# Transfer order, weight layout and one more pre-converted expert in a hybrid encoder block on eight cores

**Profiler page.** The page is one execution under the profiler, slowest core; times in us unless marked ns, Lnnn a source line. Parts: engine busy times, 40 slices in busy tenths (PEclk is TensorE's granted clock), DMA queues, the critical chain, the costliest instruction groups (busy, mean ns, idle before and its releaser), DMA issues.

```text
span 2105.0 us, 26902 instructions; the slowest of 8 cores (2053.5 to 2105.0 us)
## 1 busy us (share of the span) xinstructions
PE 1695.2 (81%) x8794; PEld 809.3 (38%) x8794; DVE 791.0 (38%) x1146; ACT 625.1 (30%) x968; POOL 757.9 (36%) x705
## 2 busy tenths in 40 slices
PE   1856799957868999235549999979988999958997
PEld 0423344434434444123224444434434444423333
DVE  2536544544374544133352222212211111225776
ACT  2301433244123333134332222212211111216665
POOL 2465411022662111031124354464553662712332
PEclk9978799989988999655569999989998888989999
DMA  9482159973741899885129999999999999974553
GB/s 200 99 147 48 41 100 156 158 218 114 117 75 41 151 163 165 162 254 174 31 62 256 247 288 271 277 281 279 285 281 266 270 286 259 246 139 150 185 180 131
DMA packets 175863, 381.76 MB, mean 181 GB/s; under 512 B 36048, under 2 KB 84048, under 8 KB 175696
## 3 DMA queue, kind: packets, MB, share of 16 engines
q1 hardware_dynamic: 108000, 276.60, 42.3%
q0 software_dynamic: 58512, 97.14, 30.5%
q10 hardware_dynamic: 9216, 6.30, 1.1%
HBM read 344.21 MB, written 114.29 MB: 218 GB/s over the span
## 4 chain that ended last, share of the span: by engine, by line
PE 51%; DMA 28%; issue 6%; DVE 5%; POOL 4%; ACT 3%; SPq 2%; ACTq 0%; POOLq 0%; DVEq 0%
PE ps L654 12%; PE ps L960 7%; DMA acc_scr<-xtC 6%; PE ps L938 6%; PE ps L943 6%; PE ps L987 6%; DMA stage<-w_exp_gate 4%; PE ps L795 3%; DMA stage<-w_exp_down 2%; DMA stage<-w_exp_up 2%; DMA xg<-h_scr,idxT 2%; DMA V<-v_scr 2%; PE ps L776 2%; DMA pt_scr<-pTs 2%; PE ps L865 2%
## 5 line engine op out<-in xcount | busy, mean ns | idle before, releaser
L654 PE MATMUL ps<-hT,WA 128*128 128x512 bf16 x1792 | 421.0, 390 | 24.0 <-DVE hT L1243 9.2
L411 POOL CAST we<-stage 128x2048 bf16<-128x2048 f32 x132 | 261.2, 1984 | 195.7 <-DMA stage<-w_exp_gate 98.6
L654 PEld LDWEIGHTS ps<-hT,WA 128*128 128x128 bf16 x1792 | 176.2, 100 | 234.4 <-issue 48.7
L938 PE MATMUL ps<-xgT,we 128*128 128x512 bf16 x1024 | 252.8, 392 | 1.1 <-DVE xgT L1550 1.1
L943 PE MATMUL ps<-xgT,we 128*128 128x512 bf16 x1024 | 251.6, 390 | 0.0
L960 PE MATMUL ps<-we,hidT 128*128 128x512 bf16 x1024 | 244.4, 398 | 4.1 <-DVE hidT L1559 3.5
L1559 DVE TENSOR_TENSOR hidT<-ps,sge 128x512 bf16<-128x512 f32 x128 | 88.5, 692 | 373.9 <-PE ps L943 373.9
L424 POOL TENSOR_SCALAR st<-st 128x1 f32<-128x1 f32 x64 | 14.2, 222 | 485.6 <-ACT h2t L1043 411.0
L1181 ACT ACTIVATE sge<-ps 128x512 f32<-128x512 f32 x128 | 76.4, 597 | 378.6 <-PE ps L938 370.0
L592 POOL DMA_INDIRECT acc_scr<-ye,idxT x64 | 101.2, 1581 | 214.9 <-DVE ye L1566 174.2
L938 PEld LDWEIGHTS ps<-xgT,we 128*128 128x128 bf16 x1024 | 102.5, 100 | 129.7 <-issue 32.7
(11 more groups left out here) (200 smaller groups left out, 2135.5 us busy)
## 6 DMA issues: line engine op xcount, KB each, us to landing
stage<-w_exp_gate SPq DMA_DIRECT2D x44, 1024.0 KB
stage<-w_exp_up SPq DMA_DIRECT2D x44, 1024.0 KB
stage<-w_exp_down SPq DMA_DIRECT2D x44, 1024.0 KB
we<-w SPq DMA_DIRECT2D x15, 2048.0 KB, 33.9
xtA<-x SPq DMA_DIRECT2D x32, 512.0 KB, 10.2
xtC<-x SPq DMA_DIRECT2D x32, 512.0 KB, 6.6
acc_scr<-xtC SPq DMA_DIRECT2D x32, 512.0 KB, 11.4
x<-acc_scr SPq DMA_DIRECT2D x32, 512.0 KB, 3.5
```

What stands on the lines that cost most here:

```text
L411: e.tensor_copy(out=WE[ex % 2][c // 4][:, 2 * (c % 4):2 * (c % 4) + 2, :], in_=stage[ch % NST][:]).then_inc(sem["wc"], 1)
L654: r = e.matmul(psf(bank), lhsT=W[:, k, c0:c0 + 128], rhs=hT[:, k, b * 512:(b + 1) * 512], start=(k == 0), stop=(k == 7))
L938: r = e.matmul(psf(2 + f % 2), lhsT=Wg[:, k, f * 128:(f + 1) * 128], rhs=xgT[sl][:, k, :], start=(k == 0), stop=(k == 7))
```

**Timings so far.**

| what | us |
|---|---|
| time, median of 3 runs | 2093.0 |
| lowest and highest run | 2089.05, 2188.61 |
| time of the profiled execution | 2106.98 |
| its span, slowest core (core 2) | 2105.0 |
| span of the other cores | 2053.5 to 2101.8 |
| TensorE busy (81% of the span) | 1695.2 |
| VectorE, GpSimd, ScalarE busy | 791.0, 757.9, 625.1 |
| software queue q0 (58512 packets, 97.14 MB) | 30.5% of 16 engines' span |
| hardware queue q1 (108000 packets, 276.60 MB) | 42.3% of 16 engines' span |
| on the chain that ended last | TensorE 51%, DMA 28%, issue 6% |

**Task.**

```python
h = rms_norm(x, norm1_g)
z = einsum("bsd,dk->bsk", h, w_in)                      # 1024 -> 3584
gates = sigmoid(z[..., 1536:] + b_gate)
y_conv = conformer_conv(z[..., :512], z[..., 512:1024], ...)   # GLU, 31 taps, LayerNorm, silu, 512 -> 1024
y_pool = multiscale_pool(z[..., 1024:1536], w_pool, pool_scale)
x = x + (gates[..., :1024] * y_conv + gates[..., 1024:] * y_pool) @ w_out
h = rms_norm(x, norm2_g)
aff = softmax(h @ w_router)                             # 16 experts
top_val, top_idx = top_k(aff per sequence and expert, 256)
x = x + scatter_add((silu(h[top_idx] @ w_gate) * (h[top_idx] @ w_up)) @ w_down * top_val)
g = sigmoid(rms_norm(x, norm3_g) @ w_pg + b_pg)
x = x + g * rms_norm(p @ w_ple, ple_norm_g)
out = rms_norm(x, final_g)
```

**Change tried.** The host now hands over w_in in 28 blocks of 128 columns and the other weights by partition, so that a weight load reads whole rows. SyncE issues the first four x tiles ahead of the constants. The loads of w_in are issued in four chunks and four gate blocks at set points, the gates and later weights each after a reload of V. CONV has six experts in place of five (18 matrices in place of 15), each matrix converted with max_dma_last_dim 1024 in place of 2048, at new points of mixing. p comes transposed from the host, is converted in DRAM during mixing and loaded once as pTall; its products are issued in halves from router step 4 on, and the rest later. The first four weight chunks of the expert behind a converted one are issued ahead of the converted weights; eight casts of expert 1 and the gathers of experts 0 and 1 have moved too.

```diff
-CONV = (2, 5, 8, 11, 14)
+CONV = (2, 4, 7, 9, 12, 14)
 DIRECT = tuple(ex for ex in range(16) if ex not in CONV)
 
 
+CHUNKS = [c + i for i in range(4) for c in (4, 0, 8)] + list(range(12, 28))
...
-    w_in = dram("w_in", [D, 3584], F32, "ExternalInput")
-    w_co = dram("w_conv_out", [512, D], F32, "ExternalInput")
-    w_pool = dram("w_pool", [4, 128, 256], F32, "ExternalInput")
-    w_out = dram("w_out", [D, D], F32, "ExternalInput")
-    w_router = dram("w_router", [D, NE], F32, "ExternalInput")
+    p_in = dram("p", [128, 32 * 256], F32, "ExternalInput")
+    w_in = dram("w_in", [28, 128, D], F32, "ExternalInput")
+    w_co = dram("w_conv_out", [128, 4 * D], F32, "ExternalInput")
+    w_pool = dram("w_pool", [128, 4 * 256], F32, "ExternalInput")
+    w_out = dram("w_out", [128, 8 * D], F32, "ExternalInput")
...
-    PTS = dram("pt_scr", [32, 128, 256], BF16, "Internal")
+    PTS = dram("pt_scr", [128, 32 * 256], BF16, "Internal")
...
-        e.dma_start(out=colpack[:], in_=colpack_d).then_inc(sem["su"], 16)
-        e.dma_start(out=g2b[:], in_=gains[1, :].partition_broadcast(128)).then_inc(sem["su"], 16)
-        e.dma_start(out=cbb[:], in_=conv_b_d[0, :].partition_broadcast(128)).then_inc(sem["su"], 16)
-
-        e.dma_start(out=ident_f[:], in_=ident_d).then_inc(sem["su"], 16)
-
         def load_a(n):
 
             e.dma_start(out=XT[n % NXT][:], in_=x[n * 128:(n + 1) * 128, :]).then_inc(sem["xld%d" % (n % NXT)], 16)
 
         for n in range(4):
             load_a(n)
+        e.dma_start(out=colpack[:], in_=colpack_d).then_inc(sem["su"], 16)
         for s in range(NSEQ):
             for n in range(16 * s + (4 if s == 0 else 8), 16 * s + 16):
                 if n >= 16 * s + NXT:
                     e.wait_ge(sem["hb"], n - NXT + 1)
                 load_a(n)
             if s == 0:
+                e.dma_start(out=cbb[:], in_=conv_b_d[0, :].partition_broadcast(128)).then_inc(sem["sf"], 16)
+                e.dma_start(out=ident_f[:], in_=ident_d).then_inc(sem["sf"], 16)
+                e.dma_start(out=g2b[:], in_=gains[1, :].partition_broadcast(128)).then_inc(sem["sf"], 16)
...
+        e.wait_ge(sem["ptc"], 16)
+        e.dma_start(out=pTall[:], in_=PTS).then_inc(sem["ept"], 16)
...
+        def load_w(ex, c12):
+            m, c = c12 // 4, c12 % 4
+            ch = 12 * ndirect(ex) + c12
+            if ch >= NST:
+                e.wait_ge(sem["wc"], ch - NST + 1)
+            e.dma_start(out=stage[ch % NST][:], in_=W32[m][ex, c * 256:(c + 1) * 256, :].rearrange("(k p) f -> p k f", p=128)).then_inc(sem["wl%d" % (ch % NST)], 16)
+
         for ex in range(NE):
             if ex in CONV:
+                for c12 in range(NST):
+                    load_w(ex + 1, c12)
                 if ex == CONV[0]:
                     e.wait_ge(sem["wcv"], 32 * 3 * len(CONV))
                 for m in range(3):
                     e.wait_ge(sem["eu" if m < 2 else "dn"], 8 * (ex - 1))
                     e.dma_start(out=WE[ex % 2][m][:], in_=W16[m][nconv(ex), :, :].rearrange("(k p) f -> p k f", p=128)).then_inc(sem["wb%d" % m], 16)
                 continue
-            for c12 in range(12):
-                m, c = c12 // 4, c12 % 4
-                ch = 12 * ndirect(ex) + c12
-                if ch >= NST:
-                    e.wait_ge(sem["wc"], ch - NST + 1)
-                e.dma_start(out=stage[ch % NST][:], in_=W32[m][ex, c * 256:(c + 1) * 256, :].rearrange("(k p) f -> p k f", p=128)).then_inc(sem["wl%d" % (ch % NST)], 16)
+            for c12 in range(NST if ex - 1 in CONV else 0, 12):
+                load_w(ex, c12)
...
+            if ex == 1 and c == 8:
+                e.wait_ge(sem["ee"], 32)
             e.tensor_copy(out=WE[ex % 2][c // 4][:, 2 * (c % 4):2 * (c % 4) + 2, :], in_=stage[ch % NST][:]).then_inc(sem["wc"], 1)
 
-        e.dma_start(out=ident_bf[:], in_=ident_d).then_inc(sem["sw"], 16)
-        e.dma_start(out=wr[:], in_=w_router.rearrange("(j p) e -> p j e", p=128)).then_inc(sem["sw"], 16)
-        e.dma_start(out=bmask[:], in_=rtab_d[:, R_ME:R_ME + 128]).then_inc(sem["sw"], 16)
-        for c0 in (512, 0, 1024):
-            e.dma_start(out=WA[:, :, c0:c0 + 128], in_=w_in[:, c0:c0 + 128].rearrange("(k p) c -> p k c", p=128)).then_inc(sem["wk0"], 16)
-        e.dma_start(out=TAPS, in_=taps_d).then_inc(sem["w48c"], 16)
-        for c0 in (640, 128, 1152):
-            e.dma_start(out=WA[:, :, c0:c0 + 384], in_=w_in[:, c0:c0 + 384].rearrange("(k p) c -> p k c", p=128)).then_inc(sem["wk1"], 16)
+        def load_chunk(i):
+
+            e.dma_start(out=WA[:, 3 * i:3 * i + 3, :, :].rearrange("p j k c -> p j (k c)"),
+                        in_=w_in[3 * i:3 * i + 3, :, :].rearrange("j p f -> p j f")).then_inc(sem["wk%d" % i], 16)
+
+        def load_gates(q):
+
+            e.dma_start(out=WA[:, 12 + 4 * q:16 + 4 * q, :, :].rearrange("p j k c -> p j (k c)"),
+                        in_=w_in[12 + 4 * q:16 + 4 * q, :, :].rearrange("j p f -> p j f")).then_inc(sem["wgt"], 16)
+
+        e.dma_start(out=ident_bf[:], in_=ident_d).then_inc(sem["sid"], 16)
+        load_chunk(0)
...
-                            max_dma_last_dim=2048).then_inc(sem["wcv"], 16)
+                            max_dma_last_dim=1024).then_inc(sem["wcv"], 16)
...
+        e.dma_start(out=wr[:].rearrange("p j e -> p (j e)"), in_=w_router).then_inc(sem["sw"], 16)
+        e.dma_start(out=bmask[:], in_=rtab_d[:, R_ME:R_ME + 128]).then_inc(sem["sw"], 16)
         for s in range(NSEQ):
             for n in range(16 * s + 4, 16 * s + 16):
                 root_a(n)
-            pool_block(s, 0, 0)
-            pool_block(s, 0, 1)
+                if n == 7:
+                    load_chunk(1)
+                if n == 11:
+                    e.dma_start(out=TAPS, in_=taps_d).then_inc(sem["w48c"], 16)
+                if n == 15:
+                    load_chunk(2)
+                    load_chunk(3)
+            for bb in range(4):
+                pool_block(s, 0, bb)
             if s == 0:
-                e.wait_ge(sem["v"], 4)
-                for k in range(8):
-                    e.dma_start(out=WA[:, k, 1536:3584], in_=w_in[k * 128:(k + 1) * 128, 1536:3584]).then_inc(sem["wgt"], 16)
-                pool_block(s, 0, 2)
-                pool_block(s, 0, 3)
-                e.wait_ge(sem["v"], 8)
-                for k in range(4):
-                    e.dma_start(out=Wco[:, k, :], in_=w_co[k * 128:(k + 1) * 128, :]).then_inc(sem["wrest"], 16)
-                for g in range(4):
-                    e.dma_start(out=Wpool[:, g, :], in_=w_pool[g, :, :]).then_inc(sem["wrest"], 16)
-                for k in range(8):
-                    e.dma_start(out=Wout[:, k, :], in_=w_out[k * 128:(k + 1) * 128, :]).then_inc(sem["wrest"], 16)
-                for i in range(1, 3):
-                    for bb in range(4):
-                        pool_block(s, i, bb)
-            else:
-                pool_block(s, 0, 2)
-                pool_block(s, 0, 3)
-                for i in range(1, 4):
-                    e.wait_ge(sem["v"], 4 * (4 + i) + 1)
-                    convert(4 + i)
-                    if i < 3:
+                for i in range(4):
+                    e.wait_ge(sem["v2"], 16 * (i + 1))
+                    if i < 2:
+                        load_gates(2 * i)
+                        load_gates(2 * i + 1)
+                    elif i == 2:
+                        e.dma_start(out=Wco[:].rearrange("p k c -> p (k c)"), in_=w_co).then_inc(sem["wrest"], 16)
+                        e.dma_start(out=Wpool[:].rearrange("p g c -> p (g c)"), in_=w_pool).then_inc(sem["wrest"], 16)
+                    else:
+                        e.dma_start(out=Wout[:].rearrange("p k c -> p (k c)"), in_=w_out).then_inc(sem["wol"], 16)
+                        for pos in range(3):
+                            convert(pos)
+                    if 1 <= i < 3:
                         for bb in range(4):
                             pool_block(s, i, bb)
+            else:
+                for i in range(4):
+                    e.wait_ge(sem["v2"], 16 * (4 + i + 1))
+                    convert(7 + i)
+                    if 1 <= i < 3:
+                        for bb in range(4):
+                            pool_block(s, i, bb)
+                e.dma_start(out=PTS, in_=p_in, max_dma_last_dim=2048).then_inc(sem["ptc"], 16)
+                for pos in range(11, 13):
+                    convert(pos)
             pool_block(s, 3, 0)
             for h in range(2):
                 ln = slice(8 * h, 8 * h + 8)
@@ -531,14 +549,15 @@
                 e.tensor_scalar(out=lrs[:, ln], in0=mv[:, ln, 1], scalar1=EPS, scalar2=None, op0=ALU.add).then_inc(sem["lnm"], 1)
                 e.wait_ge(sem["lnm"], 2 * s + h + 1)
                 e.tensor_tensor(out=lrs[:, ln], in0=lrs[:, ln], in1=mhalf[:, 0:8], op=ALU.pow).then_inc(sem["lnr"], 1)
+            e.wait_ge(sem["xn"], 16 * s + 16)
             for bb in range(1, 4):
                 pool_block(s, 3, bb)
```

(173 more changed lines are left out.)

35 lines of the change are left out of this document (15 added, 20 removed), and 2 rows, old and new, of the table OP_SEMS.

**Forecast.** No single limit: mixing a TensorE pipeline waiting for transfers at its ends, router a serial exchange, experts bound by TensorE or weights. Terms 15 + 10 + 30 + 45 + 20 = 120 us gave about 1973 us, range 1920 to 2035.

**Effect.** New time over old: 0.9583, so faster.

The changed kernel took 2003.88 us (median of 4 runs, 2000.6 to 2007.31). Its ratio to the kernel before is 0.9583, 95% interval 0.955 to 0.9617: about 4% faster, 87 us by that ratio of 2093.0 us. Executions in which one die's cores were granted a lower clock than the other's are some per cent longer and are left out of every ratio. The profiled execution of it took 2002.49 us, its span on the slowest core (again core 2) was 2000.9 us.

The account below looks back on a forecast made before the run.

Parts of the forecast that it names:

- the five terms of the forecast: Whole kernel: start 15 us, V reload 10, stores at the sequence ends 30, router 45, experts 20; sum 120 us.
- Router, forecast 45 us: Router search: steps leave the lockstep with p's stores and ScalarE copy; 55 us gained less 10 us left over.
- A step was forecast at 2.3 us: Router search: each of 32 steps estimated at 2.3 us once p's handling leaves it, giving 55 us.
- The 10 us of left-over embedding products: End of the router: embedding products left over were to cost 10 us of the 55 us gain.
- Start and V, forecast 15 + 10 us: First weight load (38.09 us) to give 15 us; reload of V in sequence one (27.88 us) to give 10 us.
- the forecast's reason: V reload in sequence one: it is slow while gate weights load; holding them back until V is reloaded gives 10 us.
- Stores at the ends of the sequences, forecast 30 us: Ends of both sequences: stores queue behind conversion traffic; fewer conversions there, in halved packets, give 30 us in all.
- in halved packets that let the stores pass: Ends of both sequences: smaller conversion packets let stores through; part of the 30 us estimate.
- Experts, forecast 20 us: Expert stage: one direct expert fewer saves about 6.3 MB, 24 us at 261 GB/s; counted as 20 us.
- the forecast's mechanism: Expert stage: fewer direct weight bytes with DMA at 0.98, and loads issued ahead of converted experts; 20 us counted.
- the clock as a possible loss: Expert stage: a denser TensorE may lose clock, read as 0.90 there; no separate size given.
- The strongest way to the other side: Mixing: conversions as true limit stretch both sequences, eating the router's gain; not faster, 2085 us; within 2%: 0.09.

**Why the prediction was right, and where its steps missed.**

The prediction was 1973 us, faster, in a range of 1920 to 2035 us; the time was 2003.88 us. Direction and range held. Of the forecast 120 us about 87 came.

**Main cause of the outcome.** The largest single part of the gain is the router: its search of 32 steps no longer waits for the embedding of p. With the old handling of p alone put back, the router took 209.2 us in place of 160.5 and the kernel 2038.42 us; with the new handling alone on the old kernel, the router took 161.0 us in place of 208.3 and the ratio was 0.9774. Second come the first loads, 25.0 us up to the first product.

**The sum.** In the profiled executions, as means over the eight cores, the five terms of the forecast came to 119.3 us, where 120 had been counted: three came out above their forecast (router 47.8, start 25.0, V 15.1) and two below (stores 17.2, experts 14.2), and that they meet is luck. What was left out is a cost of 21.9 us in the convolution of sequence 2. That leaves 97 us; the ratio says 87 us, since the profiled execution of the kernel before was a long one.

**Router, forecast 45 us: right in size, by two errors that met.** A step was forecast at 2.3 us and took 2.7 us, so the search gave 41 us (128.4 to 87.0 us on the slowest core) and not 55. The 10 us of left-over embedding products did not appear: from the end of the search to the first expert product it took 65 us both before (1036.2 to 1101.7) and after (954.8 to 1019.9), although products of the embedding were issued there. The way into the search got 3 us shorter. On that core the router as a whole gave 45.0 us, on the mean core 47.8.

**Start and V, forecast 15 + 10 us: too low.** They gave 25.0 us up to the first product and 15.1 us in the convolution of sequence 1. Issuing the constants ahead of x and all chunks of w_in at once again cost 10.6 us of the first and 9.4 us of the second: chunks that are not needed yet shared the transfer engines with x, one tile of which took 23.04 us in place of 10.68. The other 14.4 us of the start are not split further. TensorE's idle time for reloads of V in sequence 1 fell from 26.7 to 8.8 us, and was 9.5 us with the old order of the first loads; that run too has the gate weights behind the reloads, which fits the forecast's reason, but the gate weights were not moved alone.

**Stores at the ends of the sequences, forecast 30 us: a step that failed.** The prediction said that fewer conversions at the ends, "in halved packets that let the stores pass", would give 30 us. The end of sequence 2 gave 17.3 us, with TensorE's idle time there down from 33.3 to 18.3 us. The end of sequence 1 gave nothing clear: its gates took 2.3 us more, and the way from its last product with Wco to the first product of sequence 2 took 39.1 in place of 41.3 us. The stores did get faster. The median landing of a store of acc_scr was 8.7 to 11.7 us before, depending on the core, and 6.0 to 7.9 us after.

The packets are the part that was wrong. With the limit back at 2048 elements alone, the last stretch of mixing got 5.9 us shorter still and the kernel took 1980.6 us. What the halving did was to make 62% more packets in the software queue (95936 against 59072) and to hold GpSimd 39.0 to 52.5 us per core at issuing conversions, against 9.7 to 14.5 us without it. The Trainium skill, page "DMA: Bandwidth & Descriptors", section "SWDGE vs HWDGE vs iDMA", says that for its own transfers GpSimd computes a descriptor pair per operation and appends it to rings. The trace agrees that the number of pieces is paid by GpSimd: one issue took 1.04 us in the median with the small packets, 0.77 to 0.78 us with the large ones. The longest wait behind an issue was 16.5 to 22.9 us, depending on the core; a full queue would fit that, but no run shows how full it was. The same page of the Trainium skill, section "Queues, rings and completion order", says that each DMA engine takes turns between queues packet by packet; smaller conversion packets should then let stores in sooner. The trace agrees in direction: the median landing of a store of acc_scr was 6.8 us with the small packets and 7.8 us with the large (means over the eight cores). So the forecast's effect is there, about 1 us a store, and it is outweighed by what GpSimd pays.

**A term that was missing: sequence 2.** The forecast had no cost for the stretch of sequence 2 up to its gates, where four conversions in place of three now stand behind the reloads of V, and two more with the conversion of p behind them. It got 19.7 us longer; without the end of sequence 1, counted from the first product with WA, it went from 168.1 to 190.0 us. The packets are 15.1 us of that (229.1 to 214.0 us with 2048 elements alone). The conversion of p has no part in it: with the old handling of p the stretch took 229.8 us. Nor did the four round trips of V get longer than before: together they took 61.0 us on the mean core, 58.8 us before. What is left fits a new wait of TensorE for upad (the buffer that the pooling reads), 9.9 us where it was 0 before: GpSimd issues its conversions and pools only after a reload of V has landed, and upad is filled again only after the pooling. With the pooling moved ahead of these waits this wait was gone, but two matrices were then converted beside the last round trip of V, which took 29.8 us on the mean core in place of 11.1, and the stretch grew to 244.0 us. So how much a repair would give back is open.

**Experts, forecast 20 us: smaller, and only in part by the forecast's mechanism.** They gave 14.2 us on the mean core. Only 2.7 us of that are idle time of TensorE (45.0 to 42.3 us); 11.4 us are its busy time, at a granted clock of 0.975 in place of 0.961 (means over the cores). The forecast had the clock as a possible loss, and read it as 0.90 in a stretch that ran 26 us past the stage; in the stage itself this core had 0.93. Two cores of the execution before were granted 0.93 and 0.94 here and the other six 0.97; on those six the stage went from 753.9 to 741.3 us, 7 us of it idle time. On the slowest core it went from 772.5 to 754.7 us while TensorE's idle time rose from 40 to 51 us. Against five converted experts on the changed kernel the mechanism is plain: there the stage took 763.4 us with 55.4 us idle, so the sixth expert is worth 19.4 us, 13 of them waits. That is more than the whole gain of the stage, so something else in the change costs about 5 us, or chance does. With the new handling of p alone on the old kernel the stage took 762.9 us, 55.8 idle, against 758.2 and 45.0, which points at the shorter router; but the kernel before took 2117.1 us beside that run and 2093.0 us beside the kernel after, and the loads issued ahead and the moved casts were not run alone.

**The strongest way to the other side** was that conversions stretch both sequences and eat the router's gain, 2085 us. Its mechanism was real but smaller: 21.9 us in sequence 2. It did not reach the router: the last conversion was issued at 791.9 us and had landed at 821.2 us, 35 us ahead of the end of mixing on that core.

**What to carry to other kernels.**

Before a side task is put into the gaps of a serial exchange, look at what each step then waits for: here a step of 2.7 us took 4.0 us in the mean, and up to 7.4 us where a store stood in it. Weights that are not needed yet belong behind the data that is, and a bulk transfer should be issued where no round trip that an engine waits for is under way. Count an engine's cost of issuing a transfer by its number of packets: if that engine also computes, halving the packets can delay its other work by more than it helps its neighbours; here the stores landed 1 us sooner and the kernel got 1% slower. And when a stage gets shorter, look at idle time and clock apart before the cause is named.

**What the runs showed of the hardware.**

GpSimd's issue of a conversion is no constant. It took 1.04 us in the median, but once the packets were halved four waits, together 39.0 to 52.5 us long, stood between issues on each of the eight cores, the longest of them 22.9 us. No table of busy time shows them, since issuing is not counted as busy.

The same stretch of products ran at two speeds on two cores of one execution. In the windows view of the kernel after (stretch, length, busy us of TensorE, its weight loads, VectorE, ScalarE and GpSimd with their instructions, granted clock, DMA share, GB/s), core 2 and then core 7:

```profile
160.00:200.00 40.00, 19.95 (x141) 12.61 (x139) 30.56 (x80) 14.62 (x22) 23.35 (x22) 0.61 0.90 113
200.00:272.00 72.00, 72.00 (x269) 29.39 (x268) 29.16 (x40) 18.47 (x27) 18.05 (x19) 0.79 0.89 112
```

```profile
160.00:200.00 40.00, 19.71 (x135) 12.76 (x134) 28.66 (x76) 14.64 (x20) 25.01 (x24) 0.59 1.04 131
200.00:272.00 72.00, 72.00 (x348) 32.93 (x346) 35.86 (x50) 20.98 (x32) 17.90 (x20) 0.98 0.89 129
```

Both were half idle at a mean clock of about 0.6 ahead of it, and both were fully busy in it; one was granted 0.79 and did 269 products, the other 0.98 and did 348. In steps of 10 us, core 2 stood at 0.81 from 210 us on, and core 7 at 1.00, the upper of the two levels (2.4 GHz). That is why the gate stretch of sequence 1 took 200.8 us on core 2 and 188.4 us on core 7, and why differences of some us in that stretch between kernels are not read as effects of an edit.
